# Moving VectorE's operands of one block into PSUM, four banks for the index products, norm weights folded into rotation matrices, and the widest decay level on ScalarE

## The diff under test

The index product's relu stays in PSUM (written in place), in banks 4 to 7 by turns in place of 6 and 7, and VectorE's sum reads it there. A rotation's sine product and its sum are written into PSUM. For the eight attention heads the norm's weight goes into the rotation matrix and into the cosine product, and the factor 1/rms is applied as the last operation of the rotation; the separate scaling ahead of the rotation (`a_scale`) is gone, and TensorE's rotation waits for the eviction only. The last level's (64 wide) masked copies become plain copies by ScalarE. The 128x1024 difference for the chunk-end decay is gone from VectorE; ScalarE makes the eight exponentials with a per-partition bias. The end of each top-k search has one operation fewer.

```diff
         GQ, GK, GV, OG = AR[:, 18:20, :], AR[:, 20:22, :], AR[:, 22:26, :], AR[:, 26:30, :]
-        SCORE, RLU, T1 = AR[:, 30:34, :], AR[:, 35:37, :], AR[:, 37, :]
+        SCORE, ROPE_Q, ROPE_K = AR[:, 30:34, :], AR[:, 37, 0:P], AR[:, 37, P:2 * P]
         WORK, EQ = AR[:, 35, :], AR[:, 36, :]
...
         GQS, GCS = SM[:, 121:122], SM[:, 122:123]
-        RSTOK, GFM = SM[:, 124:128], SM[:, 128:136]
+        RSTOK, GFM, GLAST = SM[:, 124:128], SM[:, 128:136], SM[:, 136:144]
         VT = {"diff": 0, "mem": 4, "ab": 12, "c": 20}
...
-            def head_rstd(j, bank, out, done, nm, nr):
+            def head_rstd(j, bank, out, done, nm, nr, base):
...
                 if j >= 2:
-                    act.wait_ge(sems[done], j - 1)
+                    act.wait_ge(sems[done], base + j - 1)
                 f(out, PB[bank][:, :], ACT.Ln, scale=1.0 / P, bias=sc("eps2")).then_inc(*A.inc())
...
                         act.wait_ge(sems["idx_mm"], n + 1)
-                        if n >= 2:
-                            act.wait_ge(sems["idx_acc"], n - 1)
-                        f(RLU[:, n % 2, 0:w], PB[6 + n % 2][:, 0:w], ACT.Relu, scale=0.125).then_inc(*A.inc("idx_r"))
+                        f(PB[4 + n % 4][:, 0:w], PB[4 + n % 4][:, 0:w], ACT.Relu, scale=0.125).then_inc(*A.inc("idx_r"))
                 if i in QK_AT:
...
                     j = QK_AT.index(i - 1)
-                    head_rstd(j, 2, RA[:, j % 2, :], "a_sc", "a_mm", "a_rs")
+                    head_rstd(j, 2, RA[:, j % 2, :], "rope_ev", "a_mm", "a_rs", 5)
                 if i in LEVEL_AT and LEVEL_AT[i] < 7:
...
                     f(GE[l % 2], GE[l % 2], ACT.Exp, scale=-1.0 / 16).then_inc(*A.inc("lv_e"))
+                if i in LEVEL_AT and LEVEL_AT[i] == 7:
+                    for x, n in enumerate(LEVEL_ORDER):
+                        act.wait_ge(sems["lvl_mm"], 28 + x + 1)
+                        dst, src = (v.rearrange("p (a n) -> p a n", n=P)[0:64, :, 64:P] for v in (ATT[:, n, :], PB[4 + n][:, :]))
+                        f(dst, src, ACT.Copy).then_inc(*A.inc("lv_e"))
                 if i == 12:
...
                     f(GEB, GB, ACT.Exp, scale=1.0 / 16).then_inc(*A.inc("g_eb"))
-                    f(GED, GED, ACT.Exp, scale=1.0 / 16).then_inc(*A.inc("g_ede"))
+                    for n in range(8):
+                        p, t = divmod(n, TT)
+                        f(GED[:, p, tile(t)], GB[:, p, tile(t)], ACT.Exp, scale=-1.0 / 16, bias=GLAST[:, n:n + 1])\
+                            .then_inc(*A.inc("g_ede" if n == 7 else None))
                 if i == 28:
...
             ts(GCS, vec("gq_c"), P ** -0.5, None, ALU.mult).then_inc(*D.inc())
+            dve.wait_ge(*D.latest)
+            ts(ROPE_Q, cst("rope_a"), GQS, None, ALU.mult).then_inc(*D.inc())
+            ts(ROPE_K, cst("rope_a"), vec("gk_a"), None, ALU.mult).then_inc(*D.inc())
...
                 dve.wait_ge(sems["rope_mm"], j + 1)
-                tt(T1, PB[3][:, :], sin, ALU.mult).then_inc(*D.inc())
+                tt(PB[3][:, :], PB[3][:, :], sin, ALU.mult).then_inc(*D.inc())
+                if j >= 5:
+                    stt(x, x, GQS if j < 9 else vec("gk_a"), cos, ALU.mult, ALU.mult).then_inc(*D.inc())
+                    dve.wait_ge(*D.latest)
+                    tt(PB[3][:, :], PB[3][:, :], x, ALU.add).then_inc(*D.inc())
+                    dve.wait_ge(*D.latest)
+                    dve.wait_ge(sems["a_rs"], j - 4)
+                    tt(x, PB[3][:, :], RA[:, (j - 5) % 2, :], ALU.mult).then_inc(*D.inc("rope_ev"))
+                    return
                 tt(x, PB[2][:, :] if j == 4 else x, cos, ALU.mult).then_inc(*D.inc())
                 dve.wait_ge(*D.latest)
-                tt(x, x, T1, ALU.add).then_inc(*D.inc("rope_ev"))
+                tt(x, PB[3][:, :], x, ALU.add).then_inc(*D.inc("rope_ev"))
...
                 if h == 0:
-                    ts(SCORE[:, t, 0:w], RLU[:, n % 2, 0:w], IW[:, t, h:h + 1], None, ALU.mult, None).then_inc(*D.inc("idx_acc"))
+                    ts(SCORE[:, t, 0:w], PB[4 + n % 4][:, 0:w], IW[:, t, h:h + 1], None, ALU.mult, None).then_inc(*D.inc("idx_acc"))
                 else:
                     dve.wait_ge(*D.latest)
-                    stt(SCORE[:, t, 0:w], RLU[:, n % 2, 0:w], IW[:, t, h:h + 1], SCORE[:, t, 0:w], ALU.mult, ALU.add)\
+                    stt(SCORE[:, t, 0:w], PB[4 + n % 4][:, 0:w], IW[:, t, h:h + 1], SCORE[:, t, 0:w], ALU.mult, ALU.add)\
                         .then_inc(*D.inc("idx_acc"))
...
             b3 = GB.rearrange("p a (t n) -> p (a t) n", n=P)
-            tt(GED.rearrange("p a (t n) -> p (a t) n", n=P), b3[:, :, P - 1:P].to_broadcast([P, 8, P]), b3, ALU.subtract)\
-                .then_inc(*D.inc("g_ed"))
-
-            def a_scale(j):
-
-                x = rope_plane(5 + j)
-                dve.wait_ge(sems["a_rs"], j + 1)
-                stt(x, x, GQS if j < 4 else vec("gk_a"), RA[:, j % 2, :], ALU.mult, ALU.mult).then_inc(*D.inc("a_sc"))
+            ts(GLAST, b3[:, :, P - 1], 1.0 / 16, None, ALU.mult).then_inc(*D.inc("g_ed"))
...
                 ts(EQ[:, 0:w], s, thr, None, ALU.is_equal).then_inc(*D.inc())
-                ts(s, s, thr, None, ALU.is_gt).then_inc(*D.inc())
+                ts(s, s, thr, NEG, ALU.is_le, ALU.mult).then_inc(*D.inc())
                 dve.wait_ge(*D.latest)
...
                 dve.wait_ge(*D.latest)
-                ts(NGT, NGT, -1.0, 128.0, ALU.mult, ALU.add).then_inc(*D.inc())
+                ts(NGT, NGT, 1.0 / NEG, 128.5 - w, ALU.mult, ALU.add).then_inc(*D.inc())
                 dve.wait_ge(*D.latest)
...
                 dve.wait_ge(*D.latest)
-                tt(s, s, EQ[:, 0:w], ALU.add).then_inc(*D.inc())
-                dve.wait_ge(*D.latest)
-                ts(s, s, -1.0, -NEG, ALU.add, ALU.mult).then_inc(*D.inc())
+                stt(s, EQ[:, 0:w], -NEG, s, ALU.mult, ALU.add).then_inc(*D.inc())
...
                     mask = cst("gla_mask", 7 * P, 8 * P) if l == 0 else cst("gla_mask", (l - 1) * P, l * P)
-                    for x, n in enumerate(LEVEL_ORDER):
+                    for x, n in enumerate(LEVEL_ORDER if l < 7 else ()):
                         dve.wait_ge(sems["lvl_mm"], 4 * l + x + 1)
...
                     else:
+                        dve.wait_ge(sems["lvl_mm"], 32)
                         dve.wait_ge(sems["g_ede"], 1)
...
                             rel(l + 2, GE[l % 2])
-                if i - 1 in QK_AT:
-                    a_scale(QK_AT.index(i - 1))
                 if i - 2 in QK_AT:
...
                 else:
-                    pe.wait_ge(sems["a_sc"], j - 4)
+                    pe.wait_ge(sems["ev_dve"], EVD[QK_AT[j - 5]])
                 take(3)
...
                     return
-                mm(PB[3][:, :], cst("rope_i" if j < 5 else "rope_a"), rope_plane(j)).then_inc(*T.inc("rope_mm"))
+                mm(PB[3][:, :], cst("rope_i") if j < 5 else ROPE_Q if j < 9 else ROPE_K, rope_plane(j)).then_inc(*T.inc("rope_mm"))
                 free[3] = ("rope_ev", j + 1)
...
                             pe.wait_ge(sems["rope_ev"], 5)
-                        b = 6 + n % 2
+                        b = 4 + n % 4
                         r = slice(64 * (h % 2), 64 * (h % 2) + 64)
...
                         mm(PB[b][:, 0:(t + 1) * P], IQ[r, h // 2, tile(t)], IK[r, 0:(t + 1) * P]).then_inc(*T.inc("idx_mm"))
-                        free[b] = ("idx_r", n + 1)
+                        free[b] = ("idx_acc", n + 1)
                 if i - 1 in QK_AT:
...
```

More of the change, by code:

```diff
@@ L233, in build @@
                  "rope_mm", "rope_ev", "iw_tr", "iw_ev", "gate_mm", "gate_in", "gate_ln", "idx_mm", "idx_r",
-                 "idx_acc", "a_sq", "a_mm", "a_rs", "a_sc", "lv_d", "lv_e", "lv_in", "lvl_mm", "lvl_ev", "g_eb", "g_ed",
+                 "idx_acc", "a_sq", "a_mm", "a_rs", "lv_d", "lv_e", "lv_in", "lvl_mm", "lvl_ev", "g_eb", "g_ed",
                  "og_act", "gla_out", "g_ede", "ke_in", "ke_tr", "ke_ev", "kv2_mm", "sh_ev", "go_mm", "go_sq", "go_nm", "go_ln", "go_rs",
@@ L2304, in _ @@
                                     last.then_inc(*T.inc("lvl_mm"))
-                        free[4 + th], free[6 + th] = ("lvl_ev", 4 * l + 2 * th + 1), ("lvl_ev", 4 * l + 2 * th + 2)
+                        done, base = ("lvl_ev", 4 * l) if l < 7 else ("lv_e", 7)
+                        free[4 + th], free[6 + th] = (done, base + 2 * th + 1), (done, base + 2 * th + 2)
                 if i - 2 in QK_AT:
```

## What the kernel has to compute

```python
def mixer_ab(n, pos, w_in, gq, gk, w_gate_up, b_gate, g_gla, w_out):
    proj = n @ w_in
    (qa, ka, va, iq, ik, iw, qb, kb, vb, g_low, og) = _split(proj, AB_SIZES)
    qa = rope_partial(rmsnorm(qa.reshape(bsz, s_len, 4, 128), gq), pos)
    ka = rope_partial(rmsnorm(ka.reshape(bsz, s_len, 4, 128), gk), pos)
    iq = rope_partial(iq.reshape(bsz, s_len, 8, 64), pos)
    ik = rope_partial(ik[:, :, None, :], pos)[:, :, 0, :]
    oa = dsa_attention(qa, ka, va, iq, ik, iw)
    ...                                  # lg = log_sigmoid(gate) / 16
    ob = gla_chunked(qb, kb, vb, lg)     # gated linear attention with cumulated decay
    ...

# dsa_attention, for each block of 64 tokens:
logits = einsum('bthd,bsd->bths', iqb, ik) * 64 ** -0.5
score = einsum('bths,bth->bts', relu(logits), iwb * 8 ** -0.5)      # the index sums
score = where(key_pos < limit, score, -inf)
_, idx = top_k(score, 128)               # attention then runs over these 128 keys

# gla_chunked, inside a chunk (b is the cumulated log decay):
att[t, s] = sum_d q[t, d] * k[s, d] * exp(b[t, d] - b[s, d]),  s <= t
```

## Baseline

| | before |
|---|---|
| time, median of 3 runs | 2222.29 us (2221.98 to 2224.67) |
| the profiled execution: its time, its span | 2215.91 us, 2214.1 us |
| TensorE matmul busy | 2121.6 us (96%), 13144 instructions |
| VectorE busy | 942.4 us (43%) |
| ScalarE busy | 579.5 us (26%) |
| GpSimd busy | 1429.5 us (65%) |
| chain that ended last | TensorE 86%, VectorE 11%, ScalarE 2%, issue 2% |

### Its profile

One profiled execution on the slowest core, in us unless ns is written; L12 is line 12 of the kernel. 1 busy time (PEld: TensorE's weight loads), 2 busy tenths in 40 slices (PEclk: granted clock), 3 DMA queues, 4 the chain that ended last, 5 costly groups with the idle time before them and its releaser, 6 DMA issues.

```text
span 2214.1 us, 32698 instructions
## 1 busy us (share of the span) xinstructions
PE 2121.6 (96%) x13144; PEld 1717.8 (78%) x13144; DVE 942.4 (43%) x1466; ACT 579.5 (26%) x1161; POOL 1429.5 (65%) x1642
## 2 busy tenths in 40 slices
PE   7997999999999999999988999999999989999999
PEld 6775788778888888766766888888877768888887
DVE  7887544623320122469996421022245554210210
ACT  3135324323210121223326320021144552200210
POOL 8972323845777787755650887777765428777774
PEclk9999999999999999999999999999999999999999
DMA  5320111422333333321210333333322203333332
GB/s 181 88 77 28 51 41 60 128 63 87 106 97 101 95 95 95 91 62 56 59 58 10 105 95 95 98 100 96 95 73 62 66 29 104 96 95 95 96 99 100
DMA packets 52754, 184.32 MB, mean 83 GB/s; under 512 B 7824, under 2 KB 7952, under 8 KB 52496
## 3 DMA queue, kind: packets, MB, share of 16 engines
q1 hardware_dynamic: 52336, 181.43, 26.9%
q10 hardware_dynamic: 288, 1.11, 0.2%
HBM read 180.42 MB, written 2.10 MB: 82 GB/s over the span
## 4 chain that ended last, share of the span: by engine, by line
PE 86%; DVE 11%; ACT 2%; issue 2%; DMA 0%; SPq 0%; ACTq 0%; DVEq 0%
PE PB L1658 23%; PE PB L1659 23%; PE PB L1661 23%; PE PB L1644 10%; DVE AR L950 4%; PE PB L2034 2%; PE PB L1731 2%; ACT AR L496 2%; DVE AR L953 1%; DVE AR L1446 1%; PE PB L1647 1%; DVE SM L1443 1%; PE PB L1698 1%; PE PB L1695 1%; PE PB L1696 1%
## 5 line engine op out<-in xcount | busy, mean ns | idle before, releaser
L487 POOL TENSOR_TENSOR WL<-W,WH 128x256 fp32r<-128x256 f32 x1304 | 1064.0, 847 | 27.2
L1659 PE MATMUL PB<-AR_r,WL 128*128 128x512 f32 x2360 | 919.3, 390 | 0.0
L483 POOL TENSOR_SCALAR WH<-W 128x1024 fp32r<-128x1024 f32 x326 | 360.6, 1106 | 735.5 <-DMA W<-weights_in 735.2
L1661 PE MATMUL PB<-AR_r,WH 128*128 128x512 f32 x2360 | 582.9, 389 | 0.0
L1659 PEld LDWEIGHTS PB<-AR_r,WL 128*128 128x128 f32 x2360 | 443.6, 188 | 95.3 <-issue 4.6
L1661 PEld LDWEIGHTS PB<-AR_r,WH 128*128 128x128 f32 x2360 | 443.0, 188 | 91.9
L1658 PE MATMUL PB<-HN_r,WH 128*128 128x512 f32 x1184 | 472.8, 399 | 0.1
L1658 PE MATMUL PB<-AR_r,WH 128*128 128x512 f32 x1176 | 459.0, 390 | 0.0
L496 ACT ACTIVATE AR<-AR 128x512 f32<-128x512 f32 (+4 forms) x269 | 157.3, 623 | 764.8 <-DVE AR L953 670.3
L953 DVE SCALAR_TENSOR_TENSOR AR<-PB,AR 128x512 f32<-128x512 f32 (+3 forms) x157 | 101.5, 648 | 434.3 <-PE PB L1661 384.8
L950 DVE TENSOR_TENSOR H<-H,PB 128x512 f32<-128x512 f32 x80 | 55.0, 688 | 530.8 <-PE PB L1661 512.2
(11 more groups left out here) (117 smaller groups left out, 1339.2 us busy)
## 6 DMA issues: line engine op xcount, KB each, us to landing
W<-weights_in SPq DMA_DIRECT2D x326, 512.0 KB, 3.6
H<-x_in SPq DMA_DIRECT2D x8, 512.0 KB, 6.9
h_out<-H SPq DMA_DIRECT2D x8, 256.0 KB, 4.5
C<-constants_in SPq DMA_DIRECT2D x3, 512.0 KB, 4.6
H<-mem_in ACTq DMA_DIRECT2D x1, 1024.0 KB, 6.5
C<-constants_in SPq DMA_DIRECT2D x1, 800.0 KB, 12.0
V<-vectors_in SPq DMA_DIRECT2D x1, 640.0 KB, 10.6
C<-constants_in SPq DMA_DIRECT2D x1, 544.0 KB, 4.5
```

The lines of the kernel that those rows point to most:

```text
L483: pool.tensor_scalar(WH[:, u % RING, :], w, 1.0, 1.0, ALU.mult, ALU.mult).then_inc(sems["w_round"], 1)
L487: low = pool.tensor_tensor(WL[:, u % RING, part], w[:, part], WH[:, u % RING, part].bitcast(F32), ALU.subtract)
L1659: pe.matmul(out, ll, rh, start=False, stop=False)
L1661: ins = pe.matmul(out, lhs(k)[0], rhs(k)[0], start=False, stop=stop and k == KT - 1)
```

## Measured

Run time went down by 0.78%.

The changed kernel took 2205.47 us (median of 4 runs, 2197.97 to 2207.42) against 2222.14 us: a ratio of 0.9922, 95% interval 0.9901 to 0.9942. Timed again later with more runs beside the kernel before, it took 2204.54 against 2219.35 us, a ratio of 0.9936 (0.9921 to 0.9950). The predicted time was 2212 us, with 2204 to 2219 as its range.

A forecast was written before the change was run, and what follows sets the result against it. VectorE was taken to bound the block from 1004 us on. Savings of 9.4 us there and 2.5 us before, some 12 us, less 2 as TensorE starts to set the pace, gave 2212 us, between 2204 and 2219.

The forecast's parts named there:

- VectorE bounds the block from 1004 us on, TensorE's gaps cap the gain at about 15 us: From 1004 us VectorE is busy 149.2 of 154 us; its savings move the end by at most TensorE's 15.3 us gaps.
- The heads' rotation and scaling: Eight attention heads: each falls from 3544 ns to some 3100 ns on VectorE, 0.45 us each, 3.6 us together.
- The 128x1024 difference, the four widest copies and the shorter ends of the searches: VectorE's chain after 1004 us: difference gone 1.99 us, widest level's masked copies 1.35 us, three searches' ends about 1.5 us.
- The index sums: Three or four after 1004 us save about 0.28 us each, 1 us; four banks and shorter sums before save 2.5 us.
- 2 us come off: Deduction from the 12 us gain, as TensorE's own work starts to set the pace in some steps.
- Banks held longer: Adverse case: rotation and index banks held longer stop TensorE by 1 us in each of 16 steps, giving 2228 us.
- ScalarE has room: ScalarE, busy for 48.7 of the 154 us from 1004 us on, can take over the work moved to it.

The follow-up runs named there:

- The heads' part alone: Kernel before with only the eight heads' new rotation order and PSUM sums, the five early rotations summing from PSUM too: 2214.13 against 2220.03 us, ratio 0.9971.
- the index part alone: Kernel before with only the index change: relu in place in PSUM, four banks, sums reading PSUM: 2218.0 us, ratio 0.9988.
- The three parts: Kernel before with one each: heads' rotation and scaling (0.9971); index relu, banks and sums (0.9988); widest copies, 128x1024 difference and search ends (0.9976).

## Looking back

### Why the prediction was right, and where its terms were off

The main cause: from the last index sums to the end of the top-k searches VectorE sets the pace (149.2 of 154 us busy, TensorE idle for 15.3), and the change makes its work there shorter. About half of the gain isn't fewer operations but operations that no longer wait for GpSimd: with everything else of the change kept and only the sine products and sums of the eight attention heads written to SBUF instead of PSUM, the kernel took 7.3 us longer (2.5 to 12), of the 14 us that the whole change saves.

A VectorE operation with two operands in SBUF takes about 0.7 us on 128x512 when GpSimd is quiet, and about 1.0 us on average beside GpSimd's weight splitting. The heads' operations with one operand in PSUM take 0.69 to 0.70 us beside the same GpSimd. Silencing GpSimd in the block of the kernel before, with VectorE's program as it was and TensorE's products on stale weights, brought the ratio to 0.9935, as much as the whole change (0.9936). The two gains are alike in size, not proven to be the same microseconds: that kernel's chain from 1015 to 1085 us is nearly all TensorE's.

The Trainium skill says so in its page "SBUF — State Buffer", section "Who interferes with whom": a VectorE instruction with two SBUF inputs contends with a GpSimd instruction that reads SBUF, one with at most one SBUF input, outside the 2-port modes, does not. The rows agree: 1026 against 710 ns for the same VectorE instructions with GpSimd busy and quiet, and 691 to 699 ns with an operand in PSUM.

Point by point:

- *VectorE bounds the block from 1004 us on, TensorE's gaps cap the gain at about 15 us.* The first half held: the chain of the kernel before is VectorE's from 1015 to 1150 us. The repeat's 14 us (11 to 17.5) lie at the cap, and no run tried to pass it.
- *The heads' rotation and scaling save 3.6 us.* This term was too small. The heads' part alone measured 6.4 us (3.8 to 9.1). The number of operations per head, four, was rightly seen not to change, but 959 ns for the scaling is the mean of a group that holds index sums and only half of the scalings, and 1026 ns for the sum is also a mixed mean. One by one they took 1.04 and 1.10 us. A head cost 3.70 us before and 2.99 in the kernel with this part alone, 5.6 us for eight. In that kernel 128x1024 operations that the edit doesn't touch took 1.8 us less as well; that GpSimd met them less often is a reading, not shown. With the same new order but the sums kept in SBUF a head cost 3.81 us, and nothing was left of the heads' gain.
- *The 128x1024 difference, the four widest copies and the shorter ends of the searches save 1.99 + 1.35 + 1.5 = 4.8 us.* These alone gave 5.3 us (2.7 to 8.0), so the size fits, but two rows were taken for others. The 1.99 us belong to a decay level's difference that stays; the one that left took 1.21 us, and 0.16 us came in its place. The copies at 1117.79 us are those of the level before the widest; the widest level's, at 1132.62 us, took 1.35 us too. By the right rows the term is 3.9 us.
- *The index sums save 1 us late and 2.5 us ahead of 1004 us.* Not told apart by any run: the index part alone gave 2.7 us, with an interval from 0 to 5.1.
- *2 us come off as TensorE starts to set the pace.* In part. Right behind the index sums the changed kernel's chain is TensorE's for 16.5 us (1011.39 to 1027.89), and VectorE waits 1.22 us for it ahead of the second level's copies, where it waited for nothing before. The three parts put in one at a time multiply to 0.9935 and the whole measured 0.9936, but the intervals leave some 5 us either way, so that can't say whether 2 us were given back.
- *Banks held longer could stop TensorE and make it 2228 us.* It happened once and cost little: TensorE waited 2.01 us for an index sum before the first level's products, which ran beside the sums in the kernel before; with the index part alone it waited 2.18 us there. Over the 154 us its busy time rose from 138.7 to 144.7 us.
- *ScalarE has room.* Held: it is busy for 57.3 of the 154 us in place of 48.7.

The forecast took 10 us off, and 14 came off. That the time read 2205 and not 2208 is due to the kernel before, which took 2222 us in the first pairing and 2219 in the repeat. Of the 4 us the heads' term explains 2.0; the misread difference goes the other way by 0.9 and the deduction, 1.2 seen where 2 were taken, explains 0.8. The remaining 2 us are within the noise of the timing and stay open; the untouched 128x1024 operations, 1.8 us shorter in the changed kernel too, are a candidate. So 2204 to 2219 us held for the right reason, a shorter VectorE stretch, but with terms whose errors partly cancelled.

### What to carry to other kernels

Where GpSimd streams through SBUF all the time, the mean of a two-operand SBUF instruction of VectorE can hold a wait, here some 0.3 us on top of 0.7. List the single instructions: one kind came at 0.75 and at 1.22 us, and a group's mean can mix kinds. Where the shortest is far below the mean, put one operand or the intermediate result in a PSUM bank where one is free. It can pay only in a stretch that VectorE bounds, up to the next engine's own pace: between the second and the third level the changed kernel takes 15.4 us for two steps, and TensorE's own pace there is 15.3. Before a row of the chain is taken for an operation that will go, find its place in the program's order by the rows around it. Effects of half a per cent need many runs: of this kernel single ones spread over 14 us.

### What the runs showed of the hardware that wasn't expected

The wait goes both ways. Just ahead of the block, code that the change doesn't touch, VectorE's scaling and GpSimd's rounding start almost together. The timeline of the kernel before:

```profile
915.91 0.74 DVE L953 SCALAR_TENSOR_TENSOR HN_r<-H,SM,AR_r 128x512 fp32r<-128x512 f32 x1
915.96 1.60 POOL L483 TENSOR_SCALAR WH<-W 128x1024 fp32r<-128x1024 f32 x1 [0.53 <-DMA W<-weights_in]
```

The timeline of the changed kernel at the same two instructions:

```profile
918.91 1.60 DVE L959 SCALAR_TENSOR_TENSOR HN_r<-H,SM,AR_r 128x512 fp32r<-128x512 f32 x1
918.93 1.05 POOL L483 TENSOR_SCALAR WH<-W 128x1024 fp32r<-128x1024 f32 x1 [0.48 <-DMA W<-weights_in]
```

Once GpSimd takes 1.60 us and VectorE 0.74, once GpSimd 1.05 and VectorE 1.60; the median of GpSimd's rounding is 1055 ns from 860 to 1160 us of the kernel before, and in the trace of the changed kernel VectorE's scaling 3 us earlier takes 0.75 us. So each time one engine keeps its own pace and the other takes longer. In both rows VectorE starts first, by 0.05 and by 0.02 us, so they don't show what decides which one waits. In the second case TensorE starts its next products 0.6 us later on the same path (3.37 us after VectorE's start at 915.91 in the first, 3.93 us after 918.91 in the second). Encounters like this, decided anew by when a weight unit lands, may be why single executions of one program differ by several microseconds; no run tested that.

Writing a result into PSUM cost next to nothing: 689 and 699 ns into the bank (VectorE) against 679 to 691 into SBUF, and ScalarE's relu on 128x512 took 585 ns within PSUM, against 599 for its operations of that shape from PSUM into SBUF.
